# Second block: latent chunks interleaved with mLSTM heads, and eleven adaptive chunks placed between them

**Profiler page.** One profiled execution on the slowest core, in us unless ns is written; L12 is line 12 of the kernel. 1 busy time (PEld: TensorE's weight loads), 2 busy tenths in 40 slices (PEclk: granted clock), 3 DMA queues, 4 the chain that ended last, 5 costly groups with the idle time before them and its releaser, 6 DMA issues.

```text
span 3030.7 us, 20202 instructions
## 1 busy us (share of the span) xinstructions
PE 1657.1 (55%) x7536; PEld 1215.9 (40%) x7536; DVE 2033.8 (67%) x2426; ACT 531.6 (18%) x806; POOL 1090.2 (36%) x534
## 2 busy tenths in 40 slices
PE   7994889794970000000000000049999779899987
PEld 3773443771730000000000000049887457588876
DVE  1364120398979999999999999973444776644556
ACT  1014200111100000000000000023443214345432
POOL 0000000033548888888888888810000000000000
PEclk9997789895985555555555555569999789899998
DMA  5442845499999999999999999944655635655533
GB/s 224 139 163 100 339 170 203 147 396 422 420 421 422 422 422 422 422 422 422 422 422 422 422 421 422 422 189 138 213 188 191 253 139 195 256 195 194 194 140 110
DMA packets 122752, 882.30 MB, mean 291 GB/s; under 512 B 13728, under 2 KB 14240, under 8 KB 16416
## 3 DMA queue, kind: packets, MB, share of 16 engines
q0 software_dynamic: 73728, 536.90, 42.6%
q1 hardware_dynamic: 45920, 326.91, 29.3%
q10 hardware_dynamic: 3008, 17.21, 1.4%
HBM read 878.88 MB, written 2.10 MB: 291 GB/s over the span
## 4 chain that ended last, share of the span: by engine, by line
PE 43%; POOL 30%; DVE 10%; DMA 10%; issue 5%; ACT 1%; DVEq 0%; SPq 0%; ACTq 0%
PE psum L581 25%; POOL W L494 18%; POOL early_rows L494 12%; PE psum L551 7%; PE psum L534 6%; DMA W<-in_peer_u,W 3%; DMA early_rows<-in_peer_u,W 3%; DMA ring<-in_ada 3%; PE psum L598 1%; DVE W L1776 1%; DVE W L1704 1%; PE psum L821 1%; DMA W<-in_peer_v,W 1%; PE psum L649 1%; PE psum L609 0%
## 5 line engine op out<-in xcount | busy, mean ns | idle before, releaser
L649 PE MATMUL psum<-cst,X 128*128 128x128 f32 x64 | 11.9, 374 | 1113.7 <-DVEq L1744 1113.7
L581 PE MATMUL psum<-split,hi 128*128 128x512 f32 x1920 | 599.0, 393 | 17.1 <-DVE split L1409 17.1
L1409 DVE TENSOR_TENSOR split<-ring,split 128x1024 fp32r<-128x1024 f32 x272 | 331.1, 1225 | 380.0 <-ACT split L952 379.5
L494 POOL DMA_INDIRECT W<-in_peer_u,W x150 | 296.9, 1980 | 737.6 <-DVEq L1686 608.1
L649 PEld LDWEIGHTS psum<-cst,X 128*128 128x128 f32 x64 | 11.5, 204 | 1114.5 <-DVEq L1744 1114.5
L581 PEld LDWEIGHTS psum<-split,hi 128*128 128x128 f32 x1920 | 364.1, 190 | 97.6 <-issue 17.6
L1740 DVE SCALAR_TENSOR_TENSOR X<-W,X 128x2048 f32<-128x2048 f32 x154 | 362.1, 2352 | 22.8 <-DMA W<-in_peer_v,W 4.2
L1704 DVE CUSTOM_DVE_ANT_0 W<-W,XN 128x2048 f32<-128x2048 f32 x150 | 342.3, 2291 | 51.1 <-DMA W<-in_peer_u,W 50.6
L952 ACT ACTIVATE split<-ring 128x1024 fp32r<-128x1024 f32 x272 | 286.4, 1059 | 412.3 <-PE psum L581 411.2
L494 POOL DMA_INDIRECT W<-in_peer_v,W x154 | 338.1, 2196 | 47.6 <-issue 47.6
L551 PE MATMUL psum<-HT,ring 128*128 128x256 f32 x1280 | 279.2, 381 | 10.2 <-ACT HT L1132 9.0
(11 more groups left out here) (297 smaller groups left out, 2025.3 us busy)
## 6 DMA issues: line engine op xcount, KB each, us to landing
ring<-in_ada SPq DMA_DIRECT2D x96, 1024.0 KB, 8.0
ring<-in_odd SPq DMA_DIRECT2D x48, 1024.0 KB, 4.8
ring<-in_w_out SPq DMA_DIRECT2D x16, 1024.0 KB, 4.8
ring<-in_pq SPq DMA_DIRECT2D x16, 1024.0 KB, 7.9
ring<-in_c_k SPq DMA_DIRECT2D x16, 1024.0 KB, 7.0
ring<-in_c_v SPq DMA_DIRECT2D x16, 1024.0 KB, 9.0
ring<-in_w_even SPq DMA_DIRECT2D x16, 1024.0 KB, 4.8
ring<-in_w_odd SPq DMA_DIRECT2D x16, 1024.0 KB, 4.8
```

The lines of the kernel that those rows point to most:

```text
L494: nc.gpsimd.indirect_dma_start(row, None, t["peer_" + table], bass.IndirectOffsetOnAxis(ap=EIDX[:, c:c + 1], axis=0),).then_inc(full, 16)
L581: m = nc.tensor.matmul(dst, lhs, rhs, start=(k == 0 and b == 0), stop=(k == KD - 1 and b == 2))
L649: m = nc.tensor.transpose(o[:, kk * S + tt * P:kk * S + (tt + 1) * P], src(2 * i + kk, tt), IDENT)
L1409: TT_(split[:, to + 1024:to + 2048], ring[:, at:at + 1024], split[:, to:to + 1024], ALU.subtract)\
```

**Starting point.**

| what | value |
|---|---|
| median of three runs | 3030.91 us (3030.49 to 3031.41) |
| the profiled execution's own time | 3032.57 us |
| its span in the profile | 3030.7 us |
| TensorE matmul busy (PE) | 1657.1 us, 55% of the span |
| VectorE busy (DVE) | 2033.8 us, 67% |
| ScalarE busy (ACT) | 531.6 us, 18% |
| GpSimd busy (POOL) | 1090.2 us, 36% |
| DMA over the span | 882.30 MB, mean 291 GB/s |
| chain that ended last | PE 43%, POOL 30%, DVE 10%, DMA 10%, issue 5% |

**Task.**

```python
sh_l, sc_l, g_l = split(silu(c) @ ada_w + ada_b, 3)        # "adaptive" chunks, also for c_ctx
xm_l = x_lat * (1.0 + sc_l) + sh_l
xm_c = x_ctx * (1.0 + sc_c) + sh_c
q, k, v, o, z_m, gates, u_p, z_p = split(xm @ w_in_even)   # "latent" chunks for xm_l; k, v, gates for xm_c
qk = silu(dwconv_centered(concat([q, k]), conv_qk))
hl_f, hl_b = mlstm_scan(...)                               # 4 heads, two directions, state from the context
h = _normalize((hl_f + flip(hl_b)) * sigmoid(o)) * mh_norm_g
y_m = h * silu(z_m)
y_p = einsum(multiscale_pool(u_p), pool_w) * pool_scale * silu(z_p)
x_lat = layer_norm(ALPHA * x_lat + g_l * (concat([y_m, y_p]) @ w_out_even), ln_g, ln_b)
```

**Patch.**

- Adaptive chunks 11 to 14 leave the gather stage. Chunks 11 to 21 now stand between latent chunks (`LAT_ADA`), one before the chunk that is named, with the transposition of the row behind that chunk.
- The latent chunks have the order `LAT`. The gate transposes and first scores come after the first chunk of `l_u`; each of the four mLSTM heads follows a latent chunk (`LAT_HEAD`), pooling stands behind `l_zp`, and the transposes of `y` are split in halves around the last chunk of `l_z`. `w_even` has its halves of rows exchanged to fit, and its first pieces need only the first half of `y`.
- For `l_u`, `l_o`, `l_zp` and `l_z` GpSimd, not VectorE, computes the second part of the weights.
- The convolution reads PSUM directly, unit by unit, on VectorE: that of the context (`c_k`) stands inside the gather stage, those of `l_q` and `l_k` between the pieces of later chunks. The decay rows are read from PSUM and the weights of a head overwrite its decays.

```diff
-ADA_PEER = (11, 12, 13, 14)
-ADA_CONV = ((15, 16), (17,), (18,))
-ADA_MIX = ((19,), (), (), (), ())
-ADA_NORM = (20, 21)
 ADA_POST = (22, 23)
+
+
+
+LAT = (("l_q", 0), ("l_q", 1), ("l_k", 0), ("l_k", 1), ("l_g", 0), ("l_v", 0), ("l_v", 1), ("l_u", 0), ("l_u", 1),
+       ("l_o", 0), ("l_o", 1), ("l_zp", 0), ("l_zp", 1), ("l_z", 0), ("l_z", 1))
+LAT_ADA = {("l_q", 0): 11, ("l_q", 1): 12, ("l_k", 0): 13, ("l_k", 1): 14, ("l_v", 0): 15, ("l_v", 1): 16,
+           ("l_u", 0): 17, ("l_o", 0): 18, ("l_o", 1): 19, ("l_zp", 0): 20, ("l_z", 0): 21}
+LAT_HEAD = {("l_u", 1): 0, ("l_o", 0): 1, ("l_o", 1): 2, ("l_zp", 0): 3}
+LO_POOL = ("l_u", "l_o", "l_zp", "l_z")
...
+    def split_chunk(self, name, c, units):
+
+        for i in range(units):
+            self.unit[name, c * units + i] = len(self.unit)
+        eng = "pool" if name in LO_POOL else "dve"
+        for j in range(8):
+            self.piece[name, c, j] = len(self.piece)
+            self.lo[eng] += 1
+            self.piece_lo.append((eng, self.lo[eng]))
+            if j % 2:
+                self.slot[name, c, j // 2] = len(self.loads)
+                self.loads.append((name, c, j // 2, 2048))
+                self.release.append(("lo_" + eng, self.lo[eng]))
+            if j < 7:
+                self.piece_used += 1
+                self.piece_release.append(("piece", self.piece_used))
+            else:
+                self.piece_release.append(("unit", self.unit[name, (c + 1) * units - 1]))
...
-    p.ada(ADA_PEER)
     p.gemm("c_k", 2, 4, 4, 2048)
     p.gemm("c_g", 1, 1, 1, 256)
     p.gemm("c_v", 2, 4, 2, 2048)
     p.units("x2T", 8)
-    p.split_gemm("l_q", 2, 4)
-    p.split_gemm("l_k", 2, 4)
-    p.gemm("l_g", 1, 1, 1, 256)
-    for name in ("l_v", "l_u", "l_o", "l_z", "l_zp"):
-        p.split_gemm(name, 2, 2)
-    for chunks in ADA_CONV:
-        p.ada(chunks)
-    p.units("gT", 1)
-    p.units("mb", 4)
-    p.units("ms", 2)
-    p.ada(ADA_MIX[0])
-    for h in range(MH):
-        if h + 1 < MH:
-            for i in range(2):
-                p.unit["ms", 2 * (h + 1) + i] = len(p.unit)
-        for i in range(4):
-            p.unit["mn", 4 * h + i] = len(p.unit)
-        p.ada(ADA_MIX[h + 1])
-    p.units("rT", 4)
-    p.units("yp", 4)
-    p.ada(ADA_NORM)
-    p.units("yT", 8)
+    for step in LAT:
+        name, c = step
+        if step in LAT_ADA:
+            p.gemm(("ada", LAT_ADA[step]), 1, 4, 1, 2048)
+        if name == "l_g":
+            p.gemm("l_g", 1, 1, 1, 256)
+        else:
+            p.split_chunk(name, c, 4 if name in ("l_q", "l_k") else 2)
+        if step in LAT_ADA:
+            p.turn(LAT_ADA[step])
+        if step == ("l_u", 0):
+            p.units("gT", 1)
+            p.mlstm(0)
+        if step in LAT_HEAD:
+            h = LAT_HEAD[step]
+            for i in range(4):
+                p.unit["mn", 4 * h + i] = len(p.unit)
+            if h + 1 < MH:
+                p.mlstm(h + 1)
+        if step == ("l_zp", 1):
+            p.units("rT", 4)
+            p.units("yp", 4)
+        if step == ("l_z", 0):
+            for i in range(4):
+                p.unit["yT", i] = len(p.unit)
+    for i in range(4, 8):
+        p.unit["yT", i] = len(p.unit)
     p.units("gb0", 4)
     p.split_gemm("w_even", 4, 2)
...
-                        sp.wait_ge(sem("lo_ready"), value)
+                    elif kind in ("lo_dve", "lo_pool"):
+                        sp.wait_ge(sem(kind), value)
...
+            whole_lo("x2T", HI, LO_EVEN, WHOLE, range(0, 8, 2))
+            for name, c in LAT:
+                if name in LO_POOL:
+                    for j in range(8):
+                        n = plan.piece[name, c, j]
+                        slot = plan.slot[name, c, j // 2]
+                        pool.wait_ge(sem("hi_ready"), n + 1)
+                        at = 2048 * (slot % RING) + 1024 * (j % 2)
+                        to = 2048 * (n % PIECES)
+                        nc.gpsimd.tensor_tensor(split[:, to + 1024:to + 2048], ring[:, at:at + 1024],
+                                                split[:, to:to + 1024], ALU.subtract).then_inc(sem("lo_pool"), 1)
+            whole_lo("yT", HI_Y, LO_Y, WHOLE_Y, range(0, 8, 2))
+            whole_lo("x3T", HI, LO_ODD, WHOLE, range(0, 8, 2))
+            whole_lo("y3T", HI, LO_ODD, WHOLE, range(0, 8, 2))
...
+            def split_chunk(name, c, hi, lo, features, later=None):
 
                 n_units = 4 if features else 2
+                o = [open_unit((name, n_units * c + i)) for i in range(n_units)]
+                for j in range(8):
+                    n = plan.piece[name, c, j]
+                    eng, count = plan.piece_lo[n]
+                    pe.wait_ge(sem("lo_" + eng), count)
+                    if j == 4 and later is not None:
+                        wait_split(later, 4)
...
-            ada_group(ADA_PEER)
...
+            ada_chunk(LAT_ADA[LAT[0]])
             wait_split("x2T")
-            split_gemm("l_q", 2, LO_EVEN, True)
-            split_gemm("l_k", 2, LO_EVEN, True)
-            split_gates("l_g", LO_EVEN)
-            for name in ("l_v", "l_u", "l_o", "l_z", "l_zp"):
-                split_gemm(name, 2, LO_EVEN, False)
-            for chunks in ADA_CONV:
-                ada_group(chunks)
-
+
+            def latent_chunk(name, c):
+
+                ada = LAT_ADA.get((name, c))
+                if ada is not None and (name, c) != LAT[0]:
+                    ada_chunk(ada)
+                if name == "l_g":
+                    split_gates("l_g", LO_EVEN)
+                else:
+                    split_chunk(name, c, HI, LO_EVEN, name in ("l_q", "l_k"))
+                if ada is not None:
+                    ada_turn(ada)
+
+            def m_scores(h):
+
+                for n in (2 * h, 2 * h + 1):
+                    r = 4 * (n % 2) + h
+                    o = open_unit(("mb", n))
+                    m = nc.tensor.matmul(o[:, 0:S], IDENT[0:8, r:r + 1].to_broadcast([8, P]),
+                                         GROWS[0:8, 2 + r // 4, 0:S], start=True, stop=True)
+                    close(m, ("mb", n))
+                for i, kk in enumerate((KC2, KL2)):
+                    o = open_unit(("ms", 2 * h + i))
+                    for kt in range(2):
+                        for dd in range(2):
+                            m = nc.tensor.matmul(o[:, kt * S:kt * S + S], kk[:, 2 * h + dd, kt * P:(kt + 1) * P],
+                                                 QL2[:, 2 * h + dd, :], start=(dd == 0), stop=(dd == 1))
+                    close(m, ("ms", 2 * h + i))
+
+            def m_head(h):
+
+                for d in range(2):
+                    pe.wait_ge(sem("prob2_ready"), 2 * h + d + 1)
+                    for tt in range(TT):
+                        key = ("mn", 4 * h + 2 * d + tt)
+                        o = open_unit(key)
+
+                        tiles = [0, 1] + ([2, 3] if (tt == 1) == (d == 0) else [2 + tt])
+                        for n, kt in enumerate(tiles):
+                            v = VC[:, kt, h, :] if kt < 2 else VL[:, kt - 2, h, :]
+                            m = nc.tensor.matmul(o[:, 0:MD + 1], DEC[d][:, kt, tt * P:(tt + 1) * P], v,
+                                                 start=(n == 0), stop=(n == len(tiles) - 1))
+                        close(m, key)
+
...
+            for name, c in LAT[:8]:
+                latent_chunk(name, c)
             pe.wait_ge(sem("rows_ready"), 1)
...
+            for name, c in LAT[8:12]:
+                latent_chunk(name, c)
+                h = LAT_HEAD[name, c]
+                m_head(h)
                 if h + 1 < MH:
                     m_scores(h + 1)
-                for d in range(2):
-                    pe.wait_ge(sem("prob2_ready"), 2 * h + d + 1)
-                    for tt in range(TT):
-                        key = ("mn", 4 * h + 2 * d + tt)
-                        o = open_unit(key)
-
-                        tiles = [0, 1] + ([2, 3] if (tt == 1) == (d == 0) else [2 + tt])
-                        for n, kt in enumerate(tiles):
-                            v = VC[:, kt, h, :] if kt < 2 else VL[:, kt - 2, h, :]
-                            m = nc.tensor.matmul(o[:, 0:MD + 1], PROB[d][:, kt, tt * P:(tt + 1) * P], v,
-                                                 start=(n == 0), stop=(n == len(tiles) - 1))
-                        close(m, key)
-                ada_group(ADA_MIX[h + 1])
+
+            latent_chunk("l_zp", 1)
             pe.wait_ge(sem("poolc_loaded"), 16)
+            pe.wait_ge(sem("up_ready"), 1)
...
+            latent_chunk("l_z", 0)
+            pe.wait_ge(sem("yp_ready"), 1)
+            transposes("yT", 8, y_src)
+            latent_chunk("l_z", 1)
+            pe.wait_ge(sem("ym_ready"), 1)
+            transposes("yT", KD, y_src, first=4)
+            pe.wait_ge(sem("gate0_ready"), 1)
             gate_rows("gb0", 0)
-            wait_split("yT")
-            split_gemm("w_even", 4, LO_Y, False)
+            wait_split("yT", 2)
```

(217 more changed lines are left out.)

249 lines of the change are left out of this document (88 added, 161 removed).

**Outcome.** New time over old: 1.0121, so slower.

| | median | range | ratio to before |
|---|---|---|---|
| before | 3031.16 us | 3030.49 to 3039.73 | 1 |
| with the change | 3070.36 us | 3067.59 to 3072.42 | 1.0121 (95% interval 1.0107 to 1.0135) |

The change made the kernel 39 us slower. (The kernel before was timed again beside it, hence 3031.16 us here.) Two stretches say where: the gather stage, taken to end at the first transpose of x2 on TensorE, and the second block, taken from there to the first product with `w_even`. The windows of the two kernels, first before and then after; columns as in the earlier trace rows: stretch, us, busy us (instructions) of PE, PEld, DVE, ACT and POOL, then clock, DMA share, GB/s.

What follows compares the result with a forecast made beforehand. It took DMA to bound the gather stage and a serial stretch of 166.5 us to follow the latent projections; -38 us in the gather stage and +11 in the second block gave -27 to -30, so 3000 us, between 2970 and 3026.

Steps and rivals of the forecast that it cites:

- The gather stage gains 38 us: Gather stage: 16.8 MB fewer loads at 423 GB/s save 40 us; counted as 38 with the c_k convolution on VectorE.
- The latent products keep their durations: Second block: the latent matmul chunks were to take as long as before, with adaptive chunks added before them.
- About 10 us for each adaptive chunk with the transposition of its result, 107 in all: Second block: eleven adaptive chunks, each with 6.2 us until latent weights land, then rounding, subtraction and transposition; 107 us in all.
- The heads cost 40 us: Second block: four heads between latent chunks, four times 6.2 + 3.7 us, 40 us.
- Pooling, the last transposes and the split of y: Second block: the remaining serial work there, an estimate of 30 us.
- GpSimd as the way to a slower time: Eight latent chunks: GpSimd's 64 subtractions 1 us longer each, up to 64 us added, about 3064 us; slower had chance 0.09.
- The sum of the block: Second block: adaptive chunks, heads and pooling work total 177 us against 166.5 before, entered as +11 us.
- The sum of the gather stage: Gather stage: the forecast's net saving there, entered as -38 us.
- the forecast's sum of 27 us less: Whole kernel: -38 us in the gather stage and +11 in the second block, about -27 to -30 us.

**Why the prediction was wrong.**

The change made the kernel 39 us slower (3031.16 to 3070.36 us, ratio 1.0121, interval 1.0107 to 1.0135), where I had forecast 3000 us. The main cause: the four adaptive chunks (products of the condition vectors with 4 MB of weights each) that left the gather stage cost 52 us in the second block and gave back only 10 us in the gather stage, where the forecast had about 40 against 38. With these four alone put back, the kernel took 3030.17 us, 0.9986 (0.9976 to 0.9995) of the time before: block 509.4 us instead of 561.3, end of the gather stage 1998.4 us instead of 1988.0. The rest of the change was forecast to gain nearly 30 us and gained next to nothing: with only seven adaptive chunks in the block, the latent products still took 333.1 us instead of the 315.1 before the change.

**The gather stage gains 38 us: wrong, 13.4.** I took 16.8 MB from a stage with full DMA engines and divided by 423 GB/s. But the stretch from 674 to 844 us was full only because those loads filled it. Once they were gone, DMA ran at 401 and 300 GB/s with VectorE busy for 166 of 170 us: there VectorE selects experts and frees row buffers, and GpSimd, which issues the loads of rows, waits for it, up to 14.8 us at a time. The 27 us of transfer time lost there are the difference between 40 and 13. The kernel before already showed it: in the same stretch VectorE was busy for 160 of 170 us and waited only 7.8 us for rows, so a freer DMA could give back little more than these waits there. Whether the late loads of the context's values were to blame was tried: with the context's convolution moved forward, so that they could start, DMA reached only 324 GB/s instead of 300, the gather stage ended 5.3 us sooner, and the kernel took 3068.69 us, which the runs cannot tell from 3070.36. So VectorE, and not the order of the loads, set the pace there.

**The latent products keep their durations: wrong, 25 us more.** The fourteen chunks took 340.1 us instead of 315.1. Behind the gaps TensorE ran its first 3 to 6 us at a granted clock of 0.50, where before the change it had run from chunk to chunk at 0.99 to 1.00; a chunk of `l_u` took 22.06 us without a gap before it, a chunk of `l_o` 23.89 us behind a gap of 5.87. The Trainium skill (TensorE: Matmul & The Clock Gate, section Part 1: The HAM clock gate) says that idling sends the array's clock to half, 1.2 instead of 2.4 GHz, and that activity releases it. The trace agrees: 0.50 behind the gaps, 0.98 to 1.00 later. I had read the clock of 0.78 in the serial stretch of before and reckoned the heads and chunks that leave it at full clock, but did not see that the gaps would carry the low clock into the dense stretch: over the whole block the mean is 0.91 before and 0.90 after, so it moved and did not vanish.

**About 10 us for each adaptive chunk with the transposition of its result, 107 in all: nearly right for six, wrong for four.** From the first adaptive matmul to the first latent one, six took 8.5 to 9.9 us, and the transposition 0.95: the ring of four 1 MB slots holds adaptive weights, and the latent ones must land and be split first. Four took 13.6 to 14.2 us, since the latent chunk behind them also needed PSUM banks that a convolution frees on VectorE, behind three pieces of new weights. With the first two convolutions ahead of those pieces the kernel took 3047.68 us, 22.7 less. The eleventh, which comes first, took 8.5 us where 7.7 us of waiting had stood before the change. I had followed the ring and not the banks.

**The heads cost 40 us: nearly right.** Four times 6.2 to 6.3 us and the scores stand between the chunks with no gap of their own in front, 4 x (6.3 + 1.1 + 3.7) = 44 us with the decay rows. Behind the fourth head TensorE waits 7.68 us, which I had not counted: ScalarE starts to round the next weights only after that head's last product. That wait stands in every variant, 7.7 us, and no run here removes it. Pooling, the last transposes and the split of y took about 23 us where I had estimated 30.

**GpSimd as the way to a slower time: not the reason.** It subtracts for eight latent chunks, and I had named a slow subtraction as the strongest rival. It took 2473 ns a piece, less than the 2.9 us that I had estimated. The gaps in front of its chunks that follow an adaptive one are 5.9 to 6.3 us against 4.9 us where VectorE subtracts, so it adds about 1 us to each at most. When the loads of adaptive and latent chunks alternated slot by slot, the waits in front of five of its chunks vanished though it did the same work. That the 3064 us that I gave for a slower GpSimd lie near the measured time is chance.

The sum of the block was thus short by 43 us (54.4 measured, 11 forecast). The latent products make 25 us of this and the four chunks with the wait for banks about 18; the smaller differences nearly cancel. The sum of the gather stage was short by 25 us. Together they are the 68 us between the forecast's sum of 27 us less and the 41 us more that the two stretches show.

What the gaps cost together was measured by removing most of them: with the loads of ten adaptive chunks alternating slot by slot with the latent ones the kernel took 3024.37 us, and with the convolutions moved up as well 3004.81 us, 0.9903 (0.9885 to 0.9921) of the time before, still with all eleven chunks in the block. TensorE's idle time in the block went from 92.4 us to 45.9 and 28.3, its granted clock from 0.90 to 0.94 and 0.96. Of the 69.5 us by which the block shortened (561.3 to 491.8), 64.1 are idle time and 5.4 busy time; an adaptive chunk in four parts has more busy time than in one (4 x 1.07 against 3.64 us), so the clock alone gives back somewhat more than 5.4. That this kernel comes near the forecast time of 3000 us does not bear out the forecast, which was for gaps that stayed.

**What to carry to other kernels.**

A stage with full DMA engines gains by fewer bytes only if its other users can take the time: look at the engine that frees the buffers, here VectorE, which was busy for 160 of 170 us before the change and 166 after it, before dividing bytes by bandwidth. Work that is put between dense matmuls must not own the whole prefetch ring: here one 4 MB chunk in a ring of 4 MB meant a full refill (5 to 6 us) and a low clock behind it, and alternating the two streams slot by slot removed both. When products are moved closer together, walk the PSUM banks by number as well, since an evacuation that was far away becomes a wait.

**What the runs showed of the hardware.**

- Gaps of 5.87 and 10.56 us in front of a chunk were each followed by 4 us at a granted clock of 0.50; the latent chunks of 512 columns and two units that took 22.06 us without a gap took 23.4 to 24.9 us behind one.
- GpSimd's subtraction of 128x1024 float32 took 2473 ns against VectorE's 1225 ns, 2.02 times as long, and 128x512 took 1450 ns; so it grows less than in proportion, and doubling the smaller one had put it too high. The Trainium skill (GPSIMD Engine Reference, section 3.1 Elementwise — side-by-side cycle accounting) has 1.96 times for an add of 2048 elements; this trace, of a subtraction of 1024, agrees within a few per cent.
